# Token-major projections in a hybrid conv / gated-linear-attention / sliding-window trunk

## The chip, the cores and the metric

The kernel runs on one core of one Trainium2 chip. It is one program that takes all inputs from device memory and writes the result there. The metric is the device time of one execution in microseconds (us). TensorE (PE) multiplies, VectorE (DVE) and ScalarE (ACT) do the elementwise work, SyncE (SP) issues the weight loads. The engines run their own instruction streams and meet at semaphores.

## The reference

Two layers over 512 tokens with model width 1024, float32 throughout. Cut to what matters:

```
u = rms_norm(x, norm1_w)
cx, cb, cc, gq, gk, gv, gr, ga, sq, sk, sv, gates = split(u @ w_in)
# widths 512 512 512 256 256 512 512 16 512 128 128 3072
ya = cb * (conv3(cc * cx) + conv_b)                       # short convolution
b  = cumsum per chunk of 64 of log_sigmoid(ga @ wa2 + ba) / 16
o  = causal GLA of (q*exp(b), k*exp(-b)), v, state carried over 8 chunks
yb = rms_norm(o per head of 128, onorm_w) * silu(gr)
q, k = rms_norm per head of 64, rope on the first 16 of 64
yc = softmax with a sink over a window of 128, 8 query heads, 2 kv heads
x  = x + (sum_g sigmoid(gate_g) * (y_g @ w_branch_g)) @ w_o
h  = rms_norm(x, norm2_w)
x  = x + relu(h @ w_up)^2 @ w_down
```

## The kernel before

Activations lie with features on partitions: `xT` is eight tiles of 128 features by 512 tokens. Each fp32 product of a large matrix is done as three products of float32r values: a tensor is split into a rounded high part and the rest (`uh`, `ul` for the normed activations, `wh`, `wl` for weights, `yh`, `yl` for the branch outputs and the hidden layer), and high by high, high by low and low by high are added up in PSUM (`products`, lines 405 to 412).

The work is cut into **units**. A unit gives 128 output features for all 512 tokens in one PSUM bank (`acc0` to `acc3` in turn): 8 tiles of 128 input features, 3 products each, so 24 products with the weights stationary and 512 tokens streaming. A layer has 32 numbered projection units (one of them a void), then 48 units of gates and branch outputs, 8 of w_o and 64 of the MLP. Weights come in slabs of 256 columns (two units, 1 MB) into two buffers `raw`. Each unit's weights are split by ACT (`split_high`, line 658: copy to float32r) and then DVE (`split_low`, line 854: subtract), three units ahead (`AHEAD`), into four buffers. `split_high` of unit n waits until unit n-4 is done.

The projection stage of a layer follows a written list of words, `SEQUENCE` (line 60), that PE, ACT and DVE walk in the same order, each doing its own part of a word and skipping words in which it has none. A word that is the name of a unit is that unit: on ACT and DVE it first does the split for the unit three further on (line 75: at the word itself, or, where an SC lies between, right behind the previous unit's word), and then takes the finished bank away. The others are the small steps of the branches, which use the other four banks in turn (`FILLS`): NSUM and NROW (the row norm and its spread over the partitions), ZA, ZB and X (the forget gate and its exponentials), KT, VT, VS (transposes of keys and values to token-major), ATT, KV, GO (attention within a chunk, the states, the output of GLA), QSUM, QW, QN (the QK-norm: squares summed on PE by products with a block of ones, the factors made into rows by transposes, then scaling and rope on DVE with features on partitions), SC, SM, PT, PV (scores, softmax, transposes of the probabilities, weighted values), OSUM and ON (the output norm of GLA, done as the QK-norm). The four words cb, which come late in the old order and last in the new one, take three conv taps and a product on DVE (line 997), a copy to `yh` on ACT, and `conv_low` on DVE. The old list ends with the four words gr (input gate of the GLA output).

Lines that the prediction touches: 60 (order), 75 (place of splits), 458 (`rows`), 540 and 548 (sums of squares on PE), 555 and 490 (transposes), 526 and 530 (GO), 514 (KV), 574 (SC), 592 and 595 (PV), 663 and 857 (splits), 722 and 731 (ACT: copy of the conv output, zeroing of `mixed`), 772 and 779 (exps and scaling), 785 (copy of transposed probabilities), 792 and 1153 (high and low part of PV's output), 888, 1002 to 1011 (conv), 895 (`rsqrt`), 1048 to 1054 (ZB), 1128 to 1138 (SC on DVE).

Of the kernel before, what the change touches and what calls it, by code (L numbers as in the profile page):

```python
# [16 lines left out]
D_MODEL, SEQ, DEPTH = 1024, 512, 2  # L17
P = 128
# [11 lines left out]
for _name, _n in SIZES.items():  # L30
# [4 lines left out]
UNIT_NAMES = (["ga", "void"] + [f"gq{i}" for i in range(2)] + [f"gk{i}" for i in range(2)]  # L35
              + [f"sq{i}" for i in range(4)] + ["sk0", "sv0"] + [f"gv{i}" for i in range(4)]
              + [f"cx{i}" for i in range(4)] + [f"cc{i}" for i in range(4)]
              + [f"cb{i}" for i in range(4)] + [f"gr{i}" for i in range(4)])
UNIT = {n: i for i, n in enumerate(UNIT_NAMES)}
PROJ_UNITS = len(UNIT_NAMES)  # L40
# [32 lines left out]
SPLIT_AT, SPLIT_WITHIN = {}, {}  # L73
_previous = 0
for _n, _word in enumerate(SEQUENCE):
    if _word in UNIT:
        _early = any(w.startswith("SC") for w in SEQUENCE[_previous + 1:_n])
        if _word in ("gr1", "gr2", "gr3"):
            SPLIT_WITHIN[_previous] = UNIT[_word]
        else:  # L80
            SPLIT_AT[_previous + 1 if _early else _n] = UNIT[_word]
        _previous = _n
# [35 lines left out]
ROPE_SWAP = [(i + ROPE_HALF) % (2 * ROPE_HALF) if i < 2 * ROPE_HALF else i for i in range(32)]  # L120
# [8 lines left out]
def hybrid_trunk(nc, x, positions, params, w_in, gla_wa2, w_branch, w_o, w_up, w_down, norms, consts, gmask, out):  # L129
# [3 lines left out]
    with ctx:  # L133
# [36 lines left out]
        cu = at("conv_u", 72, [4, SEQ])  # L170
        sm = [at(f"probs{i}", (94, 76)[i], [4, 2 * P]) for i in range(2)]
        pT = at("probs_keys", 78, [2, 4, P])
        yo = at("gla_o", 80, [4, SEQ])
        gt = at("gate_tanh", 80, [4, SEQ])
        sq = at("swa_q", 84, [4, SEQ])
        pos_i = at("positions_i", 84, [SEQ], i32)
        kd = at("swa_k_twice", 88, [2, SEQ])
        vd = at("swa_v_twice", 90, [2, TT, 2, SWA_DIM])
        cosT = at("rope_cos", 92, [SEQ])
        sinT = at("rope_sin", 93, [SEQ])  # L180
        ct = at("conv_y", 94, [SEQ])
        T3 = at("temps", 95, [3, SEQ])
        T = [T3[:, i, :] for i in range(3)]
        rs_sq = T[2]
        nacc = at("norm_sum", 98, [SEQ])
        rs = at("rsqrt_rows", 99, [SEQ])
        gaT = at("gla_a", 64, [SEQ])
        rs2 = at("rsqrt_rows_mlp", 94, [SEQ])

        sqr = at("squares", 76, [4, SEQ])  # L190
        sqk = at("squares_k", 98, [SEQ])
        sqo = [at(f"squares_o{i}", (54, 55, 58, 59)[i], [SEQ]) for i in range(GLA_HEADS)]
        conv = [at(f"conv_taps{i}", (98, 96)[i], [SEQ]) for i in range(2)]
        wide = [at(f"norm_columns{i}", (72, 73, 74, 83, 75)[i], [TT, 2, SWA_DIM]) for i in range(5)]
        cst = at("consts", 100, [N_CONST])
        o = 100 * TILE + 4 * N_CONST
        gm = nc.alloc_sbuf_tensor_at("gla_mask", [P, P], i32, offset=BASE + o + (-o) % 64)
        o = o + (-o) % 64 + 512
        par = nc.alloc_sbuf_tensor_at("params", [P, N_PARAMS], f32, offset=BASE + o)
        o += 192  # L200
        wa2 = nc.alloc_sbuf_tensor_at("wa2", [GLA_RANK, 256], f32, offset=BASE + o)
        o += 1024
        small = nc.alloc_sbuf_tensor_at("small", [P, 64], f32, offset=BASE + o)
        o += 256
        nw = nc.alloc_sbuf_tensor_at("norm_weights", [P, 2 * DEPTH * KT], f32, offset=BASE + o)
        o += 128

        stat = nc.alloc_sbuf_tensor_at("stat", [P, 4, TT * HEADS_Q], f32, offset=BASE + o)
        o += 16 * TT * HEADS_Q
        stat_i = nc.alloc_sbuf_tensor_at("stat_bits", [P, TT * HEADS_Q], i32, offset=BASE + o)  # L210
        ident, ones, blk = cst[:, 0:P], cst[:, CC["ones"]:CC["ones"] + 1], cst[:, CC["blk"]:CC["blk"] + 2]
        scanm = cst[:, CC["scan"]:CC["scan"] + SEQ]
        swam = cst[:, CC["swam"]:CC["swam"] + 2 * P]
        invf, sign = cst[:, CC["invf"]:CC["invf"] + 1], cst[:, CC["sign"]:CC["sign"] + 1]

        neg4, d4, sum4, es4, den4 = ([small[:, 8 * i + 4 * j:8 * i + 4 * j + 4] for j in range(2)] for i in range(5))
        m4, qn8, one_col, zero_col = small[:, 40:44], small[:, 44:45], small[:, 45:46], small[:, 46:47]
# [4 lines left out]
        def sem(name):  # L222
# [9 lines left out]
        (par_free, hi_done, lo_done, unit_done, bank_full, ready0, ga_ready, z_biased, softplus_ready,  # L232
         b_ready, gla_exps, gla_qk, gv_ready, sv_ready, vT_ready, kendT_ready, att_ready,
         states_ready, yo_ready, yo_sq, swa_raw, swa_sq, stat_ready, wide_ready, swa_roped, vs_ready, y_val,
         y_hi, yconv_ready, ygla_ready, gr_scaled, gr_tanh, pv_hi, yswa_ready, scores_ready, exps_ready, den_ready,
# [3 lines left out]
         par_free hi_done lo_done unit_done bank_full ready0 ga_ready z_biased softplus_ready b_ready  # L239
         gla_exps gla_qk gv_ready sv_ready vT_ready kendT_ready att_ready states_ready yo_ready  # L240
         yo_sq swa_raw swa_sq stat_ready wide_ready swa_roped vs_ready y_val y_hi yconv_ready ygla_ready
         gr_scaled gr_tanh pv_hi yswa_ready scores_ready exps_ready den_ready probs_ready pprev_ready pcur_ready
         gate_scaled gate_ready mixed_done mx_hi mx_ready x_odd x_upd x_sq x_acc u_hi u_ready relu_ready hid_val
         hid_hi hid_ready angle_ready sines_ready out_copied""".split())
# [1048 lines left out]
```

## Time and profile before

| | |
|---|---|
| median of 3 runs | 1733.09 us (1728.52 to 1734.94) |
| profiled execution | 1730.09 us, span 1728.3 us |
| busy, share of the span | PE 98%, weight loads 80%, DVE 56%, ACT 36% |
| chain that ended last, by engine | PE 81%, DVE 9%, ACT 4%, DVEq 3%, issue 2% |
| products L410, L411, L412 on `uh`, `ul` | 1392 each, 550.7, 544.6 and 544.7 us busy |
| weight splits L857 (DVE), L663 (ACT) | 310.0 and 266.0 us busy for 253 of 128x1024 |
| device memory | 147.87 MB read, mean 87 GB/s |

A span is measured from the first to the last event of the one execution that the profiler took. Busy times of PE overlap, because a product's end is modelled and the next one starts before it; distances between starts say what a product costs. A row of a timeline is: start in us, duration in us, engine, line, operation, output <- inputs, shapes, count, and in brackets the idle time before it with what ended it. A PE instruction on plain float32 appears as two rows' worth of count: one product with 128 or more streaming float32 columns is counted as two, a transpose as one.

### The profile page before, as it was taken

The numbers are of one execution on the slowest core, as the hardware profiler recorded it, in microseconds if no ns is written. First come the engines' busy times: TensorE is split into PE (matmuls) and PEld (weight loads), VectorE is DVE, ScalarE is ACT, GpSimd is POOL, SyncE is SP. The second block draws the span as 40 slices with busy tenths as digits, with TensorE's granted clock in tenths as the row PEclk, the third lists the DMA queues.
The fourth block names the chain that finished last, engine by engine and source line by source line (L and its number), as shares of the span: only waits on it lengthen the run. The fifth ranks groups of instructions, "written<-read, shape, count | busy, mean of one in ns | idle before, by whom it ended". The sixth has DMA issues, their size and how long they took to land.

```text
span 1728.3 us, 22648 instructions
## 1 busy us (share of the span) xinstructions
PE 1687.9 (98%) x7728; PEld 1377.5 (80%) x7728; DVE 959.3 (56%) x1399; ACT 614.2 (36%) x951; POOL 0.2 (0%) x4
## 2 busy tenths in 40 slices
PE   5999999999999999999999999999999999999997
PEld 4787778888888888888878876788888888888886
DVE  6567466544665445454655756664455654444456
ACT  5424444322334232323343344342233432323232
POOL 0000000000000000000000000000000000000000
PEclk9999999999999999999999989999999999999999
DMA  5221112332332323232222102132222333332321
GB/s 159 81 74 50 49 49 74 119 100 73 97 122 98 98 97 98 93 101 86 86 75 90 58 25 74 49 103 93 97 97 98 98 100 95 98 97 97 97 97 50
DMA packets 142806, 151.04 MB, mean 87 GB/s; under 512 B 5984, under 2 KB 135296, under 8 KB 142720
## 3 DMA queue, kind: packets, MB, share of 16 engines
q1 hardware_dynamic: 142288, 149.63, 27.0%
q8 instruction: 44, 0.72, 0.2%
q10 hardware_dynamic: 432, 0.34, 0.1%
q14 instruction: 42, 0.34, 0.1%
HBM read 147.87 MB, written 2.10 MB: 87 GB/s over the span
## 4 chain that ended last, share of the span: by engine, by line
PE 81%; DVE 9%; ACT 4%; DVEq 3%; issue 2%; ACTq 1%; DMA 0%
PE acc L410 26%; PE acc L411 25%; PE acc L412 25%; DVE wl L857 2%; ACT wh L663 2%; ACTq L709 1%; PE bank L514 1%; DVE conv_taps L1005 1%; PE bank L540 1%; ACT probs L772 1%; DVE small L1132 1%; DVEq L1131 1%; PE bank L574 0%; PE bank L548 0%; PE bank L530 0%
## 5 line engine op out<-in xcount | busy, mean ns | idle before, releaser
L410 PE MATMUL acc<-uh,wh 128*128 128x512 f32 (+1 forms) x1392 | 550.7, 396 | 5.1 <-DVE wl L857 4.9
L412 PE MATMUL acc<-uh,wl 128*128 128x512 f32 (+1 forms) x1392 | 544.7, 391 | 0.0
L411 PE MATMUL acc<-ul,wh 128*128 128x512 f32 (+1 forms) x1392 | 544.6, 391 | 0.0
L857 DVE TENSOR_TENSOR wl<-raw,wh 128x1024 fp32r<-128x1024 f32 x253 | 310.0, 1225 | 119.3 <-ACT wh L663 96.6
L663 ACT ACTIVATE wh<-raw 128x1024 fp32r<-128x1024 f32 x253 | 266.0, 1053 | 297.6 <-PE acc L412 271.5
L410 PE MATMUL acc<-yh,wh 128*128 128x512 f32 (+1 forms) x832 | 323.9, 389 | 0.6 <-DVE yl L1163 0.6
L411 PE MATMUL acc<-yl,wh 128*128 128x512 f32 (+1 forms) x832 | 323.7, 389 | 0.0
L412 PE MATMUL acc<-yh,wl 128*128 128x512 f32 (+1 forms) x832 | 323.7, 389 | 0.0
L410 PEld LDWEIGHTS acc<-uh,wh 128*128 128x128 f32 (+1 forms) x1392 | 261.4, 188 | 65.8 <-issue 9.2
L412 PEld LDWEIGHTS acc<-uh,wl 128*128 128x128 f32 (+1 forms) x1392 | 261.2, 188 | 57.8 <-issue 0.7
L411 PEld LDWEIGHTS acc<-ul,wh 128*128 128x128 f32 (+1 forms) x1392 | 261.7, 188 | 55.1 <-issue 1.0
L410 PEld LDWEIGHTS acc<-yh,wh 128*128 128x128 f32 x832 | 156.2, 188 | 33.8 <-DVE yl L1163 1.5
L412 PEld LDWEIGHTS acc<-yh,wl 128*128 128x128 f32 x832 | 156.2, 188 | 32.7
L411 PEld LDWEIGHTS acc<-yl,wh 128*128 128x128 f32 x832 | 156.2, 188 | 32.2
L1225 DVE TENSOR_TENSOR temps<-acc,rsqrt_rows_mlp 128x512 f32<-128x512 f32 x64 | 44.3, 692 | 124.6 <-PE acc L412 124.6
L1214 DVE TENSOR_TENSOR temps<-temps 128x512 f32<-128x512 f32 x64 | 44.3, 692 | 124.0 <-ACTq L823 123.5
L822 ACT ACTIVATE temps<-acc 128x512 f32<-128x512 f32 x64 | 38.4, 600 | 171.8 <-PE acc L412 171.8
L802 ACT ACTIVATE gate_tanh<-gate_tanh 128x512 f32<-128x512 f32 x48 | 30.4, 633 | 183.2 <-DVEq L1178 183.2
L1177 DVE TENSOR_TENSOR gate_tanh<-acc,rsqrt_rows 128x512 f32<-128x512 f32 x48 | 33.1, 690 | 88.2 <-PE acc L412 87.7
L1216 DVE TENSOR_TENSOR yl<-temps,yh 128x512 fp32r<-128x512 f32 x64 | 44.3, 693 | 44.7 <-ACT yh L825 44.7
L672 ACT ACTIVATE uh<-xT,norm_weights 128x512 fp32r<-128x512 f32 x40 | 28.9, 723 | 109.2 <-DVEq L1229 56.9
L857 DVE TENSOR_TENSOR wl<-raw_branch,wh 128x512 fp32r<-128x512 f32 x48 | 33.3, 693 | 56.1 <-ACT wh L663 55.7
(162 smaller groups left out, 1054.4 us busy)
## 6 DMA issues: line engine op xcount, KB each, us to landing
raw<-in_w_in_dram SPq DMA_DIRECT2D x54, 1024.0 KB, 5.2
raw<-in_w_up_dram SPq DMA_DIRECT2D x32, 1024.0 KB, 5.3
raw<-in_w_down_dram SPq DMA_DIRECT2D x32, 1024.0 KB, 4.9
raw_branch<-in_w_branch_dram SPq DMA_DIRECT2D x12, 1024.0 KB, 5.0
raw<-in_w_o_dram SPq DMA_DIRECT2D x8, 1024.0 KB, 5.0
x_tokens<-in_x_dram SPq DMA_DIRECT2D x4, 512.0 KB, 7.3
out_dram<-x_tokens SPq DMA_DIRECT2D x4, 512.0 KB, 2.7
consts<-in_consts_dram SPq DMA_DIRECT2D x1, 384.0 KB, 9.1
```

The lines of the kernel that those rows point to most:

```text
L410: nc.tensor.matmul(acc[b][0:m, :], h[:, k, :], right_h(k), start=k == 0, stop=False)
L411: nc.tensor.matmul(acc[b][0:m, :], h[:, k, :], right_l(k), start=False, stop=False)
L412: return nc.tensor.matmul(acc[b][0:m, :], lo[:, k, :], right_h(k), start=False, stop=k == n - 1)
L663: nc.scalar.activation(split_view(wh, base, pos), raw_view(base, pos), ACT.Copy).then_inc(hi_done, 2 if base == 0 and pos == 0 else 1)
L672: nc.scalar.activation(uh[:, k, :], xT[:, k, :], ACT.Copy, scale=weight).then_inc(u_hi, 1)
L802: nc.scalar.activation(gt[:, pos % 4, :], gt[:, pos % 4, :], ACT.Tanh, scale=0.5).then_inc(gate_ready, 1)
L822: nc.scalar.activation(T[pos % 2], a[:], ACT.Relu).then_inc(free, 1)
L857: V.tensor_tensor(split_view(wl, base, pos), raw_view(base, pos), split_view(wh, base, pos).bitcast(f32), ALU.subtract).then_inc(lo_done, ...
L1177: V.tensor_tensor(gt[:, pos % 4, :], a[:], rs[:], ALU.mult).then_inc(free, 1)
L1214: V.tensor_tensor(t, t, t, ALU.mult).then_inc(hid_val, 1)
L1216: V.tensor_tensor(yl[:, pos, :], t, yh[:, pos, :].bitcast(f32), ALU.subtract).then_inc(hid_ready, 1)
L1225: V.tensor_tensor(T[2], a[:], rs2[:], ALU.mult).then_inc(free, 1)
```

## The change

The projections of the values (gv), of q, k and v of the window attention (sq, sk with sv), of the forget gate's low-rank input (ga) and of the GLA output gate (gr) change sides: the activations `uh`, `ul` (128 features by 128 tokens) are stationary, and two rows of weight tiles stream, 512 columns wide (272 for sk, sv and ga together, called kva). Such a unit (`token_unit`) covers two of the eight input tiles and all four token tiles; four units in a row add up in all four banks, and the fourth leaves each bank with 128 tokens on partitions. Norm factors are then per-partition scalars, squares are summed along the free axis, and rope works on 16 of 64 columns. What needs features on partitions is transposed back: AT (ga), KD (k), QT (q), YT (GLA output). QSUM, QW, QN, VT, VS, OSUM and ON fall away; QS, QM, QR, OS and YG on DVE replace them. The GLA output is token-major (GO has two words for two halves of the tokens). PV, the scores and the sinks group heads so that both kv heads are used at once, in the two column halves of the array. The order of the words is new.

```diff
-SEQUENCE = """ga NSUM gq0 NROW gq1 ZA gk0 ZB gk1 sq0 sq1 X0 X1 sq2 sq3 KT0 KT1 ATT0 sk0 ATT1 sv0 QSUM gv0 QW
-VS0 QN4 gv1 VT0 QN0 gv2 VT1 QN1 KV0 gv3 VT2 SC0 QN2 cx0 VT3 GO0 SM0 SC1 cx1 ATT2 GO1 PT0 SM1 SC2
-KV1 QN3 cx2 ATT3 GO2 PV0 PT1 SM2 SC3 cx3 GO3 PV1 PT2 SM3 cc0 OSUM PV2 PT3 SC4 cc1 SM4 SC5 ON0
-cc2 PV3 PT4 SM5 SC6 ON1 cc3 PV4 PT5 SM6 SC7 ON2 cb0 PV5 PT6 SM7 ON3 cb1 PV6 PT7 cb2 PV7 cb3 gr0
-gr1 gr2 gr3""".split()
+SEQUENCE = """gq0 NSUM gq1 NROW gk0 gk1 kva0 kva1 kva2 kva3
+sq0 AT sq1 ZA sq2 sq3 QS gv0 QM ZB gv1 QR X0 KD QT0 gv2 X1 QT1 gv3 QT2 QT3 KT0 KT1
+gr0 SC0 ATT0 gr1 SM0 ATT1 KV0 gr2 PT0 SC1 KV1 gr3 PV0 SM1 GO0
+cx0 PT1 SC2 GO1 cx1 PV1 SM2 OS cx2 PT2 SC3 YG0 cx3 PV2 SM3 YG1 YT0 cc0 PT3 SC4 YT1 cc1 PV3 SM4 YT2
+cc2 PT4 SC5 YT3 cc3 PV4 SM5 cb0 PT5 SC6 cb1 PV5 SM6 cb2 PT6 SC7 cb3 PV6 SM7 PT7 PV7""".split()
...
+            def token_unit(l, pos):
+                part = pos % 4
+                cols = KVA_COLS + GLA_RANK if is_kva(0, pos) else 2 * SLAB_COLS
...
+                for t in range(TT):
+                    if part == 0:
+                        pe.wait_ge(acc_free[t], l * (UNITS // 4) + pos // 4 + 1)
+                    s = slice(t * P, (t + 1) * P)
+                    for row in range(2):
+                        k = 2 * part + row
+                        nc.tensor.matmul(acc[t][:, 0:cols], uh[:, k, s], h[:, row, 0:cols], start=k == 0, stop=False)
+                        nc.tensor.matmul(acc[t][:, 0:cols], ul[:, k, s], h[:, row, 0:cols], start=False, stop=False)
+                        last = nc.tensor.matmul(acc[t][:, 0:cols], uh[:, k, s], lo[:, row, 0:cols], start=False,
+                                                stop=k == KT - 1)
...
+                    elif kind in ("KD", "QT"):                                   # PE
+                        slot = SWA_HEADS if kind == "KD" else 2 * i
+                        b = open_bank(l, word)
+                        pe.wait_ge(q_roped, l + 1)
...
+                    elif kind == "YT":                                           # PE
+                        b = open_bank(l, word)
+                        pe.wait_ge(ytok_ready, l * 2 + 2)
...
                         elif kind == "cb":                                       # ACT
-                            act.wait_ge(y_val, l * 8 + i + 1)
-                            nc.scalar.activation(yh[:, i, :], conv[i % 2][:], ACT.Copy).then_inc(y_hi, 1)
-                        elif kind == "gr":
...
+                            act.wait_ge(conv_val, l * 4 + i + 1)
+                            nc.scalar.activation(yh[:, i, :], conv[i % 2][:], ACT.Copy).then_inc(conv_hi, 1)
                             nc.scalar.activation(mixed[:, 2 * i:2 * i + 2, :], zero_col.unsqueeze(2).broadcast_to([P, 2, SEQ]),
                                                  ACT.Copy)
...
+                        elif word == "sq3":                                      # DVE
+                            for t in range(TT):
+                                a, free = acc[t], acc_free[t]
+                                dve.wait_ge(sq_sq, l * 4 + t + 1)
+                                V.tensor_reduce(ssq[:, t, 0:SWA_HEADS]..., sqr[:, t % 2, :]..., AX.X, ALU.add)
+                                V.tensor_tensor(qt[:, t, 0:SWA_HEADS, :]..., a[:]..., par[:, PC["qn"]:...]..., ALU.mult)
...
+                    elif kind == "QS":                                           # DVE: factors of 40 head rows
+                        for t in range(TT):
+                            V.tensor_scalar(ssq[:, t, :], ssq[:, t, :], rsq64[:, t:t + 1], EPS, ALU.mult, ALU.add)
+                        V.drain()
+                        inverse_root(ssq..., fq..., stat[:, 2, :], stat_i[:])
...
+                    elif kind == "QM":
+                        V.tensor_tensor(qt[:], qt[:], fq[:].unsqueeze(3).broadcast_to([P, TT, HEADS_Q, SWA_DIM]), ALU.mult)
+                    elif kind == "QR":
+                        V.tensor_tensor(rot[:, :, :, 0:ROPE_HALF], x2, heads(nsin8, ROPE_HALF), ALU.mult)
+                        V.tensor_tensor(rot[:, :, :, ROPE_HALF:2 * ROPE_HALF], x1, heads(sin8, ROPE_HALF), ALU.mult)
+                        V.drain()
+                        V.tensor_tensor(both, both, heads(cos16, 2 * ROPE_HALF), ALU.mult)
+                        V.drain()
+                        V.tensor_tensor(both, both, rot[:], ALU.add)
+                        V.drain().then_inc(q_roped, 1)
...
+                    elif kind == "YG":
+                        for t in (2 * i, 2 * i + 1):
+                            for h in range(GLA_HEADS):
+                                V.scalar_tensor_tensor(out=o, in0=o, scalar=fo[:, t, h:h + 1], in1=rg[t][:, h, :],
+                                                       op0=ALU.mult, op1=ALU.mult)
+                        V.drain().then_inc(ytok_ready, 1)
...
-                    for pos in (0, 2):
+                    for pos in range(AHEAD):
                         split_high(0, 0, 0, pos)                                 # and split_low, ahead of layer 0
```

SP loads gq0's slab ahead of `raw_ga`, `params` and `wa2` (before: behind them). The slabs of token units are 4 tiles of 512 columns (256 for kva) instead of 8 tiles of 256.

## Rows read from the trace of the kernel before

**Rows 1.** Windows, both projection stages: length, busy time (count) by engine, clock, DMA
```profile
24.13:278.00 253.87, 248.24 (x1230) 195.39 (x1231) 160.15 (x294) 110.09 (x213) 0.00 (x0) 0.97 0.22 67
867.56:1125.20 257.64, 249.89 (x1231) 198.77 (x1231) 156.47 (x290) 107.94 (x209) 0.00 (x0) 0.97 0.20 62
```

**Rows 2.** Timeline of PE in a projection unit, every third product
```profile
276.27 0.39 PE L410 MATMUL acc<-uh,wh 128*128 128x512 f32 x1
...
276.95 0.39 PE L410 MATMUL acc<-uh,wh 128*128 128x512 f32 x1
```

**Rows 3.** Timeline of PE, 32 of QSUM's 40 instructions
```profile
93.35 3.63 PE L540 MATMUL bank<-consts,squares 128*128 128x2 f32 x32
```

**Rows 4.** Timeline of PE, two transpose groups and KV behind them
```profile
117.61 0.60 PE L490 MATMUL bank<-consts,v_features 128*128 128x128 f32 x4
118.05 0.60 PE L555 MATMUL bank<-consts,norm_columns 128*128 128x128 f32 x4
119.02 2.53 PE L514 MATMUL bank<-gla_v_tokens,gla_k_end_tokens 64*64 64x128 f32 x32 [0.38 <-ACTq L751]
```

**Rows 5.** Timeline of PE, states in GO, scores of two banks and of one
```profile
137.54 1.77 PE L530 MATMUL bank<-gla_q,gla_states 64*128 64x64 f32 x14
139.15 1.13 PE L574 MATMUL bank<-swa_k_twice,swa_q 64*128 64x256 f32 x8
...
150.34 1.13 PE L574 MATMUL bank<-swa_k_twice,swa_q 64*128 64x256 f32 x4
```

**Rows 6.** Timeline of PE, the two products of one PV
```profile
231.91 1.02 PE L592 MATMUL bank<-probs_keys,swa_v_twice 128*128 128x512 f32 x2
232.76 1.02 PE L595 MATMUL bank<-probs_keys,swa_v_twice 128*128 128x512 f32 x2
```

**Rows 7.** Groups by line, a step of the reciprocal root on 40 columns
```profile
L909 DVE SCALAR_TENSOR_TENSOR stat<-stat 128x40 f32<-128x40 f32 x3 | 0.6, 201 | 0.2
```

**Rows 8.** Timeline of DVE, first and last operation of ZB
```profile
55.85 1.23 DVE L1048 SCALAR_TENSOR_TENSOR gla_k_in<-gla_b,gla_exp_b 128x1024 f32<-128x1024 f32 x1 [0.17 <-issue]
...
59.56 1.23 DVE L1054 TENSOR_TENSOR temps<-gla_b 128x1024 f32<-128x1024 f32 x1
```

**Rows 9.** Timeline of ACT and DVE over cb1 and PV6
```profile
239.32 1.06 ACT L663 ACTIVATE wh<-raw 128x1024 fp32r<-128x1024 f32 x1 [0.27 <-issue]
240.41 1.23 DVE L857 TENSOR_TENSOR wl<-raw,wh 128x1024 fp32r<-128x1024 f32 x1 [2.06 <-ACT wh L663]
241.73 0.69 DVE L888 TENSOR_TENSOR yl<-conv_taps,yh 128x512 fp32r<-128x512 f32 x1
...
245.44 0.69 DVE L1011 TENSOR_TENSOR conv_taps<-acc,conv_taps 128x512 f32<-128x512 f32 x1
...
246.99 0.77 ACT L792 ACTIVATE yh<-bank 64x256 fp32r<-64x256 f32 x2
247.86 0.86 DVE L1153 TENSOR_TENSOR yl<-bank,yh 64x256 fp32r<-64x256 f32 x2 [1.73 <-ACT yh L792]
```

**Rows 10.** Timeline of ACT and DVE: SM, SC's start, exps first and last, PT's copy
```profile
225.60 1.71 ACT L779 ACTIVATE probs<-probs,small 128x256 f32<-128x256 f32 x4 [1.04 <-DVEq L1145]
225.86 1.29 DVE L1128 TENSOR_TENSOR probs<-bank,consts 128x512 f32<-128x512 f32 x2 [0.33 <-issue]
...
229.07 0.51 ACT L772 ACTIVATE probs<-probs,small 128x256 f32<-128x256 f32 x1 [1.77 <-DVEq L1139]
...
231.06 0.19 ACT L774 ACTIVATE small<-small 128x4 f32<-128x4 f32 x1
...
235.74 0.60 ACT L785 ACTIVATE probs_keys<-bank 128x512 f32<-128x512 f32 x1
```

**Rows 11.** Groups by line, ACT zeroing two tiles of `mixed`
```profile
L731 ACT ACTIVATE mixed<-small 128x1024 f32<-128x1024 f32 x1 | 1.0, 1042 | 0.0
```

**Rows 12.** Windows of PE around an idle time: length, busy (count), clock, DMA, GB/s
```profile
211.00:213.00 2.00, 0.46 (x6) 1.00 0.00 0
...
214.00:216.00 2.00, 2.00 (x8) 0.65 0.00 0
```

More of the change, by code:

```diff
@@ L34 @@
 SLAB_COLS = 256
[L35 to L38, printed above, removed]
+UNIT_NAMES = ([f"gq{i}" for i in range(2)] + [f"gk{i}" for i in range(2)]
+              + [f"{kind}{i}" for kind in ("kva", "sq", "gv", "gr") for i in range(4)]
+              + [f"{kind}{i}" for kind in ("cx", "cc", "cb") for i in range(4)])
 UNIT = {n: i for i, n in enumerate(UNIT_NAMES)}
+TOKEN_KINDS = ("kva", "sq", "gv", "gr")
+KVA_COLS = 256
 PROJ_UNITS = len(UNIT_NAMES)
@@ L193, in hybrid_trunk @@
[L193 to L200, printed above, removed]
+        cu = at("conv_u", 100, [4, SEQ])
@@ L201, in hybrid_trunk, with after @@
+        conv = [at(f"conv_taps{i}", (98, 94)[i], [SEQ]) for i in range(2)]
+        o = 106 * TILE
+        def after(name, shape, dt=f32):
+            nonlocal o
+            t = nc.alloc_sbuf_tensor_at(name, [P] + shape, dt, offset=BASE + o)
+            o += -(-4 * int(np.prod(shape)) // 64) * 64
+            return t
+        cst = after("consts", [N_CONST])
+        gm = after("gla_mask", [P], i32)
+        par = after("params", [N_PARAMS])
         wa2 = nc.alloc_sbuf_tensor_at("wa2", [GLA_RANK, 256], f32, offset=BASE + o)
@@ L202, in hybrid_trunk @@
         o += 1024
[L203 to L211, printed above, removed]
+        raw_ga = after("raw_ga", [KT, GLA_RANK])
@@ new lines, in _ @@
+                        for c in range(4 * i, 4 * i + 4):
+                            to = slice(GLA_CHUNK * (c % 2), GLA_CHUNK * (c % 2 + 1))
+                            for pair in range(2 if c else 0):
+                                at_o = slice((c // 2 % 2 * 2 + pair) * P, (c // 2 % 2 * 2 + pair + 1) * P)
+                                for odd in range(2):
+                                    r = GLA_DK * odd
+                                    last = nc.tensor.matmul(both[odd][to, at_o],
+                                                            gq[r:r + GLA_DK, pair, c * GLA_CHUNK:(c + 1) * GLA_CHUNK],
+                                                            S[r:r + GLA_DK, pair, c - 1, :], start=False,
+                                                            stop=c % 4 >= 2 and pair == 1)
+                                    if c % 4 == 3 and pair == 1:
+                                        last.then_inc(bank_full, 1)
+                    elif kind == "YT":
@@ new lines, in _ @@
+                        pe.wait_ge(qT_ready, l * 5 + 3 + 2 * half)
+                        both = [open_bank(l, word + part) for part in "ab"]
+                        first = 0 if n else P
+                        for j in range(2):
+                            for odd in range(2):
+                                r = SWA_DIM * odd
+                                last = nc.tensor.matmul(
+                                    both[odd][:, j * 2 * P + first:(j + 1) * 2 * P],
+                                    sq[r:r + SWA_DIM, 2 * half + j, n * P:(n + 1) * P],
+                                    kd[r:r + SWA_DIM, (n - 1) * P + first:(n + 1) * P], start=True, stop=True)
+                                if j == 1:
+                                    last.then_inc(bank_full, 1)
@@ L950, in _ @@
                 if k == 5:
-                    for pos in (0, 2):
+                    for pos in range(AHEAD):
                         split_low(0, 0, 0, pos)
```

647 lines of the change are left out of this document (330 added, 317 removed).

## The prediction, made before the changed kernel ran

> **What bounds the kernel now.** I read the busy shares first: TensorE 98%, DVE 56%, so only two things can move the time: what TensorE has to do, and what makes it stand. Then the table of windows for the stretch that the change rewrites, the projection and branch stage, from the first projection matmul to the first gate matmul. It lasts 253.9 us in layer 0 and 257.6 us in layer 1; TensorE is busy for 248.2 and 249.9 of them, so it stands for 5.6 and 7.8, and the granted clock averages 0.97 in both [rows 1]. The rest (gates, w_o, MLP) keeps its instructions and I leave it unchanged. Then TensorE's timeline for what each small group costs, and last DVE's and ACT's timelines, because they feed those groups.
>
> **TensorE's work, per layer.** The unit of account is the start-to-start distance, since ends are modelled. A 512-column product of the stream takes 0.227 us (three in 0.68) [rows 2], a unit of 24 takes 5.44.
> Removed: three units (ga, sk0, sv0), 16.3; the 40 instructions of QSUM and 32 of OSUM at 0.11 each [rows 3], 7.9; 14 transpose groups (VT, VS, QN, ON) at 0.43, the distance of two of them [rows 4], 6.0; 14 PV products, each two instructions of 0.43 [rows 6], 12.0; 56 state instructions of GO at 0.115 (14 of them take 1.61 us until the next group starts) [rows 5], 6.4. Together 48.6.
> Added: four kva units, 96 products of 272 columns. No row has that size. A product can cost no more than 0.227 and no less than a small instruction with full weights, 0.12 [rows 2, 5]; with the stream's time per column it is 0.13, and I take that: 12.5. Ten transpose groups (AT, KD, QT, YT), 4.3. The states now have 64-column weights in four quarters of the array, as KV has: 0.08 [rows 4], 4.3. PV is twice as many products, half as wide, in two column halves: serially the same 12.0; if the halves run side by side 6.0. That they can is seen on row halves: four SC instructions (one bank) take 1.13 us and eight (two banks, other rows of the array) also 1.13 [rows 5]. I take 6.0. Together 27.1.
> Net 21.5 less; I use 21. The bounds: 15.9 without the side-by-side PV, 6.6 if kva costs a full row too, 24 at best with the pairs of ATT and SC that now alternate.
> The Trainium skill ("TensorEngine Tiling (Array Packing)", Key Properties) says that changing the tiling mode drains TensorE. This speaks against GO and PV, which now use quarter tiles and column halves. The trace bounds it: from the start of a full-size transpose group to KV on quarter tiles 0.97 us pass, of which 0.43 are the group and 0.38 a wait for ACT, so 0.16 at most are left for the change [rows 4]. By the rule, with some 20 changes of mode added per layer, up to 3 us per layer would go and the time would be 1780; without it 1774.
>
> **The waits that this adds.** Here I walk the written order on each engine; in it a word of the sequence is done in the same order by all three, so whatever stands ahead of a step on ACT or DVE delays it. Split of a weight slab: ACT 1.06, then DVE 1.23 [rows 9].
> *KD.* TensorE does sq3, gv0, gv1 and then KD, which waits for the roped q and k. DVE cannot start before sq3 is done. Count from there. The four tiles (reduce 0.7 and multiply 0.7 each, partly during sq3): done at 4.6. QS: 4 scalings, 11 rsqrt steps at 0.27 (0.20 and a drain [rows 7]), 2 products: 9.0. Split of gv3: 10.3. QM, 2560 elements at the slope between 512 and 1024 elements (0.69 and 1.23 [rows 9]), 2.8: 13.2. ZB, 4.9 plus drains [rows 8]: 18.2. Now ACT does ZB's three exps of 1024 elements, 3.2, and only after them the split of the next unit, 1.1: 22.6. DVE's half of that split: 23.9. QR, two of 320 and two of 640 elements: 26.8. TensorE has had 11.4 us of work. Stall 15.4 us. A floor: without the wait for ACT and with the tiles quicker, 10.
> *YT0.* After cx3 TensorE has PV2 (0.9 or less), then YT0 waits for YG1. From the end of cx3: PV2 on TensorE, ACT 0.8, DVE 0.9 [rows 9], SM3 0.5, YG1 of 8 products of 128 columns, 2.4: ready 6.1 us after cx3. Stall 5.2.
> *The end of the stage.* Old and new differ most here: the cb words came with gr behind them and no SC; now SC5, SC6, SC7 stand between them and nothing follows. The cb step can be read off: split 239.32 to 241.6, conv_low, taps and the product 241.73 to 246.13, ACT's copy, PV's high part 246.99, its low part to 248.7 [rows 9]. Added between them are SC: DVE 3.2, ACT 2.2, SM on ACT 1.7 [rows 10], and the zeroing of `mixed`, 1.04, that moves from gr to cb [rows 11]. So from one conv_val to the next: ACT copy and zeroing 1.7, split high 1.1, low 1.3, SC 3.2, conv_low and taps 3.7, product 0.7: 11.7 us, where TensorE has 7.5 or 6.4 of work. Walked from the end of cb0's unit (0): conv_val of cb0 6.3 (SM5 and a split are ahead of it); PT5 copied (two of 0.6 [rows 10]) at 10.5, so PV5 waits 2.3; conv_val of cb1 18.0, PV5 low 21.4, SM6 23.6, so PT6 waits 7.2; conv_val of cb2 30.4, PT6 copied 34.5, PV6 waits 2.7; conv_val of cb3 42.1, PV6 low 45.5, SM7 47.7, so PT7 waits 12.8; PV7 waits 0.6 and the gates start at 50.1 instead of 24.2. Stall 25.9 us with 0.2 at PT5. A floor, if DVE had no arrears: 6 at PT7 alone (product, copy, zeroing, PV high and low, SM, less PV6) and some 4 ahead of it.
> *Small ones*: 0.5 at gv0, 0.5 at GO1 (both want a bank that a copy frees).
> Sum 47.5 us per layer, floor 24.
> The cover for everything else holds: splits are three units ahead; slabs for token units are loaded the same time ahead; SP now sends raw_ga, par and wa2 behind gq0's slab, needed two units later.
>
> **Clock.** TensorE stood most of the stretch from 211 to 213, and from 214 to 216 the granted clock was 0.65 instead of 1.00 [rows 12], so from 2.4 to 1.2 GHz, and some 1.7 us are lost each time. The old stage loses 0.03 of 254, 7.6 us, partly behind QSUM and OSUM, which go. Five long stalls cost about 8.5. I take 1 more per layer. The Trainium skill ("TensorE: Matmul & The Clock Gate", Why this matters for your kernels) says that idle gaps bring the clock back to half; the trace agrees with the number just given.
>
> **Start.** ACT and DVE do three splits instead of one and the small ga ahead of the last normed tiles: 1.8 and 2.2 us; the rope tables, now 32 elements wide, give some back to ACT at first. NSUM and all behind it 2 us later.
>
> **Sum.** Layer 0: -21 - 5.6 + 47.5 + 1 = +21.9. Layer 1: -21 - 7.8 + 47.5 + 1 = +19.7. Start +2. Together +43.6. The profiled execution took 1730.1 us (span 1728.3 and 1.8 around it); the median of three was 1733.1. Predicted 1730.1 + 43.6 = 1774 us.
>
> **Rivals.**
> *The chains are shorter, the work counts (other side).* Place: DVE between sq3 and KD, and at the four cb. If the stalls are at their floors (24 per layer), layer 0 is -1.6, layer 1 -3.8, start +2: 1727 us. It tips where the stalls per layer fall to some 25 us. For it: both floors come from the same rows; against: ACT's place in the order is written in the code, and each operation has its measured length.
> *No stall to speak of* (TensorE stays fed as now): -42 and about 6 of old waits: 1682 us. For it only that DVE is 56% busy; against it that KD must wait at least for sq3, QS, QM and QR, which alone take as long as gv0 and gv1.
> *The narrow products bring nothing*: kva at 0.227 and PV serial, 6.6 saved instead of 21: 1730.1 + 43.6 + 28.8 = 1803 us. For it: no row has 272 columns or column halves; against it [rows 4, 5].
> *Stalls in between*, some 36 per layer: 1751 us.
>
> **How the numbers follow.** Forecast 0.62 (own range 1758 to 1790); in between 0.14 (1742 to 1758); narrow products no gain 0.10 (1790 to 1810); floors 0.08 (1718 to 1742); no stalls 0.06. Within 0.5% (1724.4 to 1741.8; about what a measurement of this kernel can tell from no change) lies most of the fourth case and little else: 0.07. Faster 0.08, slower 0.85. The range 1741 to 1798 leaves out some 0.19.
>
> **What would show it.** Right: TensorE's waits headed by the KD transposes, about 15 us each layer, then the last PT groups and YT0; DVE and ACT alternating with short gaps over the last four cb units; kva products 0.13 us apart; the two halves of a PV within 0.43. Wrong: KD waits under 10 us, PT7 under 6, or the stage shorter than 254 us in spite of them. Wrong too if the gates or the MLP change by more than 2 us.

## The result, and the profile after

The changed kernel takes 1763.8 us (median of 4 runs, 1761.8 to 1764.7), the kernel before 1734.0 (1728.5 to 1736.2): a ratio of 1.0184 [1.0166, 1.0203]. The prediction was 1774 us, with a range of 1741 to 1798. Profile against profile it is 1764.3 - 1730.1 = +34.2 us where the sum said +43.6.

The same two windows as [rows 1], from the first projection product to the first gate product, columns as there:

```profile
23.65:298.26 274.61, 226.46 (x1192) 178.78 (x1192) 150.64 (x285) 117.47 (x242) 0.00 (x0) 0.90 0.20 62
889.32:1158.61 269.29, 222.15 (x1193) 176.45 (x1193) 145.42 (x279) 116.16 (x239) 0.00 (x0) 0.91 0.19 61
```

Layer 0's stage is 274.6 us long instead of 253.9 (+20.7), layer 1's 269.3 instead of 257.6 (+11.7): 32.4 of the 34.2 us. TensorE is busy for 21.8 and 27.7 us less, and stands for 48.2 and 47.1 us instead of 5.6 and 7.8. The granted clock fell from 0.97 to 0.90 and 0.91. Where it stands, from the waits of TensorE (us in total over both layers, times, the longest):

```profile
PE bank L636 <- ACT probs L852: 40.9, 6, 13.1
PE bank L556 <- DVEq L1151: 29.0, 2, 14.5
PE bank L615 <- DVEq L1194: 12.4, 2, 6.2
...
PE bank L644 <- ACTq L859: 7.8, 4, 2.3
PE bank L597 <- ACT probs_keys L858: 3.2, 2, 1.6
```

L636 is PT (the transposes of the probabilities), L556 is KD (the roped keys), L615 YT, L644 PV, L597 GO. All wait for DVE or ACT, though these two are busy for only about half of the stage (150.6 and 117.5 us of 274.6). How that can be is seen in DVE's and ACT's timelines (start, us, operation, the idle time ahead and what ended it). First KD's chain, DVE in layer 0; TensorE's last product of sq3 ends at about 88.7 us:

```profile
96.62 1.23 DVE L932 TENSOR_TENSOR wl_rows<-raw_branch,wh_rows 128x1024 fp32r<-128x1024 f32 x1
98.07 2.83 DVE L1138 TENSOR_TENSOR swa_qk_tokens<-swa_qk_tokens,factors_qk 128x2560 f32<-128x2560 f32 x1 [0.22 <-issue]
100.97 1.23 DVE L1117 SCALAR_TENSOR_TENSOR gla_k_in<-gla_b,gla_exp_b 128x1024 f32<-128x1024 f32 x1
...
104.68 1.23 DVE L1123 TENSOR_TENSOR squares<-gla_b 128x1024 f32<-128x1024 f32 x1
110.38 1.22 DVE L932 TENSOR_TENSOR wl_rows<-raw_branch,wh_rows 128x1024 fp32r<-128x1024 f32 x1 [4.48 <-ACT wh_rows L723]
111.75 0.49 DVE L1144 TENSOR_TENSOR rope_rotated<-swa_qk_tokens,rope_minus_sin 128x320 f32<-128x320 f32 x1
```

and ACT beside it:

```profile
105.94 1.06 ACT L816 ACTIVATE gla_exp_b<-gla_b 128x1024 f32<-128x1024 f32 x1 [13.26 <-DVE squares L1123]
...
109.30 1.06 ACT L723 ACTIVATE wh_rows<-raw_branch 128x1024 fp32r<-128x1024 f32 x1 [0.23 <-issue]
```

QM (98.07) is done at 100.9, and QR (111.75), which needs nothing but QM, starts 10.9 us later. In between stand ZB on DVE (100.97 to 105.9) and a split of which the written order puts ACT's half behind ZB's three exps: ACT idles 13.26 us for DVE, then DVE 4.48 us for ACT, and TensorE stands at KD all the while:

```profile
114.62 1.94 PE L556 MATMUL bank<-consts,swa_qk_tokens 128*128 128x128 f32 x8 [14.52 <-DVEq L1151]
```

At the end of the stage ACT shows the same pattern, from cb2's product to PT7:

```profile
276.95 1.04 ACT L802 ACTIVATE mixed<-small 128x1024 f32<-128x1024 f32 x1
...
283.96 0.51 ACT L845 ACTIVATE probs<-probs,small 128x256 f32<-128x256 f32 x1 [3.38 <-DVEq L1219]
...
288.54 0.63 ACT L801 ACTIVATE yh<-conv_taps 128x512 fp32r<-128x512 f32 x1 [2.42 <-DVEq L1091]
289.08 1.04 ACT L802 ACTIVATE mixed<-small 128x1024 f32<-128x1024 f32 x1
290.25 0.77 ACT L865 ACTIVATE yh<-bank 64x256 fp32r<-64x256 f32 x2
292.70 1.70 ACT L852 ACTIVATE probs<-probs,small 128x256 f32<-128x256 f32 x4 [1.69 <-DVEq L1225]
```

From one zeroing of `mixed` to the next 12.1 us pass; the forecast had 11.7 between two conv_val. From 276.95 to the scaling at 292.70 ACT is idle three times for DVE, and DVE waits in turn for the split and for PV's high part. PT7 starts only after that scaling:

```profile
268.84 1.97 PE L636 MATMUL bank<-consts,probs 128*128 128x128 f32 x8 [5.91 <-ACT probs L852]
279.94 1.38 PE L644 MATMUL bank<-probs_keys,swa_v 128*64 128x256 f32 x8 [1.61 <-ACTq L859]
294.46 1.97 PE L636 MATMUL bank<-consts,probs 128*128 128x128 f32 x8 [13.14 <-ACT probs L852]
```

Eight of these instructions take 1.09 us at a granted clock of 1.00 (PT5, at 244.22); here, after the wait, 1.97.

### The profile page after: what moved, and what is told of

It reads as the page before. It is cut to its first block, busy times and chain, and to the rows that moved or that the text cites. A ratio compares the mean times of both kernels' runs of the same rounds, so it can differ in the third digit from the quotient of the medians.

```text
span 1762.5 us, 22411 instructions
## 1 busy us (share of the span) xinstructions
PE 1639.2 (93%) x7656; PEld 1340.0 (76%) x7656; DVE 924.9 (52%) x1365; ACT 623.4 (35%) x1000; POOL 0.2 (0%) x4
## 4 chain that ended last, share of the span: by engine, by line
PE 77%; DVE 11%; ACT 4%; DVEq 3%; issue 2%; ACTq 2%; DMA 0%; SPq 0%
PE acc L448 23%; PE acc L449 23%; PE acc L450 23%; PE acc L475 2%; PE acc L476 2%; PE acc L477 2%; DVE wl L932 2%; ACT wh L723 1%; ACTq L768 1%; DVE small L1212 1%; DVEq L1211 1%; ACT probs L852 1%; DVE wl_rows L932 1%; DVE conv_taps L1084 1%; ACT probs L845 0%
## 5 line engine op out<-in xcount | busy, mean ns | idle before, releaser
L448 PE MATMUL acc<-uh,wh 128*128 128x512 f32 x1152 | 457.4, 397 | 8.7 <-DVE wl L932 8.1
L449 PE MATMUL acc<-ul,wh 128*128 128x512 f32 x1152 | 452.7, 393 | 0.0
L450 PE MATMUL acc<-uh,wl 128*128 128x512 f32 x1152 | 452.1, 392 | 0.0
L932 DVE TENSOR_TENSOR wl<-raw,wh 128x1024 fp32r<-128x1024 f32 x227 | 277.9, 1225 | 79.0 <-ACT wh L723 57.2
L448 PEld LDWEIGHTS acc<-uh,wh 128*128 128x128 f32 x1152 | 219.3, 190 | 62.4 <-issue 15.4
L450 PEld LDWEIGHTS acc<-uh,wl 128*128 128x128 f32 x1152 | 218.8, 190 | 46.3
L449 PEld LDWEIGHTS acc<-ul,wh 128*128 128x128 f32 x1152 | 219.3, 190 | 44.6
L475 PE MATMUL acc<-wh_rows,uh 128*128 128x512 f32 (+1 forms) x256 | 96.4, 376 | 0.3
L476 PE MATMUL acc<-wh_rows,ul 128*128 128x512 f32 (+1 forms) x256 | 94.1, 368 | 0.0
L477 PE MATMUL acc<-wl_rows,uh 128*128 128x512 f32 (+1 forms) x256 | 93.9, 367 | 0.0
```

What stands on the lines that cost most here:

```text
L448: nc.tensor.matmul(acc[b][:], h[:, k, :], right_h(k), start=k == 0, stop=False)
L449: nc.tensor.matmul(acc[b][:], h[:, k, :], right_l(k), start=False, stop=False)
L450: return nc.tensor.matmul(acc[b][:], lo[:, k, :], right_h(k), start=False, stop=k == n - 1)
L475: nc.tensor.matmul(acc[t][:, 0:cols], uh[:, k, s], h[:, row, 0:cols], start=k == 0, stop=False)
L476: nc.tensor.matmul(acc[t][:, 0:cols], ul[:, k, s], h[:, row, 0:cols], start=False, stop=False)
L477: last = nc.tensor.matmul(acc[t][:, 0:cols], uh[:, k, s], lo[:, row, 0:cols], start=False, stop=k == KT - 1)
```

## The experiments

Each was timed in three rounds against the kernel before on the same chip. The medians of before were 1731.6 us (QR, YT0, the zeroing, the row halves), 1732.4 (gv1, the scores, the orders together, the sums) and 1733.7 (the last two orders). All but one start from the changed kernel. Where a run is set against the change (1763.8 us, its before 1734.0), the two were timed on different chips, so differences of 2 or 3 us aren't told apart.

Some whole executions are split into three sums over slices of 1 us: the time that TensorE stands, the time lost to the clock (busy time times the missing share of the granted clock), and the rest, which is work at full clock. The work is 1673.0 us before, and 1614 to 1616 in the changed kernel and in every other order of its words; with the row halves undone it is 1617.0.

**QR ahead of ZB.** The order alone:

```diff
-QS gv0 QM ZB gv1 QR X0 KD
+QS gv0 QM QR gv1 ZB X0 KD
```

> Only the order of two words changes: QR (rope) goes ahead of gv1 and of ZB (forget gate sums and its three exps), so the order is QS gv0 QM QR gv1 ZB X0 KD. Theory of the chain (DVE and ACT do the words in order, KD waits for all that is written ahead of QR): DVE reaches the end of QR about 16 us after sq3 instead of 26, KD's wait falls from 14.5 to about 5 us in each layer, nothing new waits for ZB before KT0, and the time falls by some 19 us, to about 1745. Rival (DVE simply has too much work between sq3 and gv3, whatever its order): the wait only moves to KT0 or ATT0, and the time falls by less than 6 us.

Measured 1741.9 us (1739.4 to 1743.8), ratio to before 1.0054 [1.0033, 1.0075]: 22 us less than the change. Of its waits:

```profile
PE bank L556 <- DVEq L1151: 7.6, 2, 3.8
```

The wait at KD falls from 14.5 to 3.8 us a layer, 21.4 over both, and the time by the same: the order of two steps on DVE was two thirds of the loss (22.5 of 34.2 us, profile against profile).

**gv1 ahead of ZB.** The same place, with another edit: QR stays behind ZB, but the split that gv1's step carries goes ahead of ZB and its exps.

```diff
-QS gv0 QM ZB gv1 QR X0 KD
+QS gv0 QM gv1 ZB QR X0 KD
```

> Only gv1 goes ahead of ZB (QM gv1 ZB QR X0 KD): DVE still does ZB ahead of QR, but the split that stands at gv1 is no longer behind ZB's three exps on ACT. Theory: of the 14.5 us that KD waits, 4.3 are DVE waiting at that split for ACT (3.2 for the exps, 1.1 for the high part); KD waits for about 10.2 in each layer, the time falls by 8 to 9 us. Rival (DVE's own work is all that counts): KD's wait stays above 13.5 and the time within 2 us.

Measured 1756.3 us, ratio 1.0130 [1.0092, 1.0168], 7.5 less than the change:

```profile
PE bank L556 <- DVEq L1151: 20.4, 2, 10.2
```

The wait is the forecast 10.2. With the run before, the 14.5 us fall into three parts: some 4.3 that DVE loses to ACT's exps, 6.4 for ZB and the split that still stand ahead of QR here and not there, and 3.8 that neither order removes.

**YT0 behind cc0.**

```diff
-YG1 YT0 cc0 PT3 SC4 YT1
+YG1 cc0 YT0 PT3 SC4 YT1
```

> Only YT0 goes one unit later, behind cc0. Theory: its wait of 6.2 us per layer is the time DVE needs for PV2's low part, SM3 and YG1 while TensorE has nothing to do; behind cc0 (5.4 us) it shrinks to under 1.5 us and the waits at the end of the stage stay at 24.4 us: 10 to 12 us less in all, about 1753. Rival: DVE is in arrears by then anyway, and what YT0 gives back PT6 and PT7 take: these grow by 5 us per layer and the time stays within 3 us of 1764.

Measured 1756.4 us, ratio 1.0138 [1.0108, 1.0167]: 7.4 less, where 10 to 12 were expected. Of its waits:

```profile
PE bank L636 <- ACT probs L852: 41.4, 6, 13.1
...
PE bank L625 <- DVE yl L1198: 7.1, 2, 3.6
...
PE bank L615 <- DVEq L1194: 1.1, 2, 0.5
```

The wait at YT0 goes (12.4 to 1.1), but SC4 now waits 3.6 us a layer for the bank that YT0 frees later: part of the stall had only moved. The PT waits at the end stay (41.4 against 40.9); those at PV fall from 7.8 to 5.4.

**The zeroing of `mixed` at cc** instead of cb: on ACT, one line moved.

```diff
 act.wait_ge(conv_val, l * 4 + i + 1)
 nc.scalar.activation(yh[:, i, :], conv[i % 2][:], ACT.Copy).then_inc(conv_hi, 1)
+elif kind == "cc":
 nc.scalar.activation(mixed[:, 2 * i:2 * i + 2, :], zero_col ...)
```

> Only the zeroing of mixed (1.04 us on ACT) moves from the four cb words to the four cc words. Theory (at the end of the stage ACT and DVE wait for each other in turn, so that each ACT operation of the cb words lengthens the chain, though ACT is busy for 35% only): 1.0 us less at each of the four cb, the waits of PT and PV at the end fall from 24.4 to about 20.5 us per layer, the time by 7 to 8 us, to about 1756. Rival (the end is bound by what DVE has to do): ACT's operation is no part of it and the time stays within 2 us.

Measured 1756.6 us, ratio 1.0134 [1.0106, 1.0162]: 7.2 less, as forecast. The PT waits fall from 40.9 to 36.8, the PV waits from 7.8 to 3.4. An operation of 1.04 us on an engine that is half idle cost 0.9 us each of the eight times, because it stood in the chain between DVE and ACT.

**The later scores earlier.** From SC4 on the scores, and what follows from them, stand further ahead, and cb2 and cb3 carry nothing:

```diff
-cx0 PT1 SC2 GO1 cx1 PV1 SM2 OS cx2 PT2 SC3 YG0 cx3 PV2 SM3 YG1 YT0 cc0 PT3 SC4 YT1 cc1 PV3 SM4 YT2
-cc2 PT4 SC5 YT3 cc3 PV4 SM5 cb0 PT5 SC6 cb1 PV5 SM6 cb2 PT6 SC7 cb3 PV6 SM7 PT7 PV7
+cx0 PT1 SC2 cx1 PV1 SM2 GO1 cx2 PT2 SC3 OS cx3 PV2 SM3 SC4 cc0 PT3 SM4 SC5 YG0 cc1 PV3 PT4 SM5 SC6
+cc2 PV4 PT5 SM6 SC7 YG1 cc3 PV5 PT6 SM7 YT0 YT1 cb0 PV6 PT7 YT2 YT3 cb1 PV7 cb2 cb3
```

> Only the words behind GO0 get another order: the last scores SC7 are done between cc2 and cc3 instead of between cb2 and cb3, with one SC per unit from cx3 on, and the YG and YT words go with them; the four cb stand alone at the end, as in the kernel before. DVE, ACT and TensorE do the same operations. Theory: the waits of the end (24.4 us per layer) and YT0's (6.2) come from SC and cb being on the same chain; they fall to under 5 us together, the low clock behind them goes too, and the time falls by 50 to 60 us, to about 1707. Rival (behind cx0 DVE has nearly as much work as TensorE, about 80 of 90 us, so it stays in arrears in any order): the waits move to the SC and PT words between cx3 and cc3, and the time stays above 1735.

Measured 1721.3 us, ratio 0.9932 [0.9906, 0.9958]: 42.5 less than the change, and faster than before. Of its waits:

```profile
PE bank L625 <- DVE yl L1233: 13.1, 2, 6.5
PE bank L615 <- DVE yl L1233: 11.8, 4, 5.6
...
PE bank L636 <- ACT probs L852: 5.7, 4, 2.0
```

The PT waits fall from 40.9 to 5.7 over both layers, but a new one of 6.5 us at a score and 5.6 at a YT come up, both for a bank that PV's low part frees late. The stall at the end was thus a matter of where the scores stood, not of how much there is to do; the forecast of 1707 held the removal and not what came in its place. Over the whole execution TensorE stands for 88.6 us instead of 123.3, and the loss to the clock falls from 24.2 to 16.8: a sixth of the gain is the clock's.

**Orders together.** The tail of the scores, the zeroing at cc, QR ahead of ZB, and KD one unit later (`QS gv0 QM QR gv1 ZB X0 gv2 KD QT0 X1 gv3`):

> The order of the run before (scores early), with QR ahead of gv1 and ZB, KD and QT0 one unit later (behind gv2), and the zeroing of mixed at cc. Theory: the added waits go nearly all (46.7 us per layer to under 7), the smaller work of TensorE stays: the stage is about 228 us in layer 0 and 224 in layer 1 against 253.9 and 257.6 before, and the time is 1730 - 26 - 34 = 1670 to 1680. Rival: what DVE and ACT must do in this stage does not fit beside the smaller work; 1695 or more.

Measured 1709.3 us, ratio 0.9864 [0.9828, 0.9899]; a miss, since 1670 to 1680 was forecast. TensorE still waits, mostly for banks:

```profile
PE bank L625 <- DVE yl L1234: 15.2, 2, 7.6
PE bank L615 <- DVE yl L1234: 10.0, 4, 4.6
...
PE bank L563 <- ACT swa_q L827: 9.1, 3, 4.6
...
PE bank L556 <- ACT swa_k L827: 5.4, 2, 2.7
```

KD itself is ready in time, but the copy of its bank on ACT stands behind ZB's exps, so the bank comes free late. And a round of scores takes DVE 11.2 us (from the one subtraction at 204.72 to the next at 215.97) where TensorE has one unit of 5.4 and its small groups.

**The same with the zeroing back at cb:**

> The run with all orders changed, but with the zeroing of mixed back at the four cb, where no scores stand any more. In that run a score word comes back on DVE every 11.2 us (scores 3.4, exps on ACT 2.2, the zeroing 1.0, split high and low 2.4, PV and SM 1.6 and gaps) where TensorE has some 8.2 us of work. Theory: the zeroing is again a link of the chain, now at cc; without it the rounds shorten by 1.0 each and the waits at SC, PT and YT fall by 3 to 4 us per layer, the time by 6 to 8 us, to about 1702. Rival: the waits come from banks alone, which DVE frees late for its own reasons; within 2 us of 1709.

Measured 1706.4 us (1705.2 to 1707.6), ratio 0.9838 [0.9818, 0.9858]: 2.8 less than with it at cc, where 6 to 8 were expected. The two runs were on different chips and the intervals of their ratios overlap; the profiled executions differ by 0.9 us. So in the new order the place of the zeroing no longer matters in a way that these runs could tell. This is the lowest time that I have, 1.6% ahead of the kernel before and 3.3% ahead of the change.

**A third order**, with ZB behind gv3, GLA's steps later, the scores one per unit, YG and YT at cb, and other tiles under the second convolution buffer:

> A third order of the same words: ZB and its exps only behind gv3 (so that the copies of KD, QT0 and QT1 on ACT are not behind the wait for DVE's ZB), GLA's words one unit later, scores SC2 to SC7 spread over cx0 to cc2 with a pause at cx2 and cc0/cc3, YG0 and YG1 behind the last scores, YT words between the cb units, zeroing at cb (and the second conv buffer at a place that nothing else uses then). Theory: with a score round of some 10 us given 8.2 us of work on the average but pauses between, the waits of the stage fall from 20.4 us in layer 0 to under 10 and the time to 1685 to 1695. Rival: DVE and ACT in turn are full whatever the order: 1705 or more.

Measured 1710.4 us, ratio 0.9858 [0.9836, 0.988]: the time that the rival gave. The waits have other names (SC 4.9 at the longest, PV 3.6, KV and KT 2.8). Over the whole execution TensorE stands a little less than in the order before (69.9 against 72.5 us), but loses more to the clock (23.4 against 18.1), so the shorter waits brought nothing. That DVE and ACT are full whatever the order, as the rival has it, isn't shown; whether an order exists that leaves TensorE no waits stays open.

**Row halves in turn or not.** The change also lets ATT and SC alternate between the upper and the lower half of the array. Undone here:

```diff
-for t in range(TT):
-    for odd in range(2):
+for odd in range(2):
+    for t in range(TT):
```

> Only the order of the products within ATT and SC goes back to one half of the array's rows first, then the other, as the kernel before has it; all else as changed. It tests why TensorE's work fell by more than I forecast. Theory: products on alternating row halves run side by side, in ATT 32 instructions per layer at 0.07 us instead of 0.14; undone it costs 2.3 us per layer at ATT and 0 to 2.5 at SC (part of SC lies ahead of waits at the end of the stage, which take it up): 4 to 9 us more in all, about 1770. Rival: the instructions were only measured at another granted clock, the order of the halves does nothing: within 2 us.

Measured 1763.4 us, ratio 1.0172 [1.0143, 1.0201]: no change in time; a miss, I had expected 4 to 9 more. ATT in this kernel, where the next group begins 1.64 us later:

```profile
143.60 1.71 PE L572 MATMUL bank<-gla_q,gla_k_in 64*128 64x128 f32 x16
145.24 2.02 PE L583 MATMUL bank<-gla_v_tokens,gla_k_end_tokens 64*64 64x128 f32 x26
```

and in the changed one, where it begins after 1.09 us:

```profile
143.41 1.16 PE L572 MATMUL bank<-gla_q,gla_k_in 64*128 64x128 f32 x16
144.50 2.56 PE L583 MATMUL bank<-gla_v_tokens,gla_k_end_tokens 64*64 64x128 f32 x32
```

The turns are worth 0.55 us a group for ATT and nothing for SC (7.4 against 7.6 us a layer). It doesn't reach the time, since ATT is followed by stalls whose ends DVE and ACT set: over the whole execution the work is 2.1 us more (1617.0 against 1614.9) and TensorE stands 2.1 us less (121.2 against 123.3).

**Before, with few of the sums.** On the kernel before, 32 of QSUM's 40 and 24 of OSUM's 32 instructions are left out, to see what these narrow sums (one or two columns each) cost there.

```diff
-for i in range(5):
+for i in (4,):
...
-for h in range(GLA_HEADS):
+for h in (GLA_HEADS - 1,):
```

> The kernel before the change, with 32 of QSUM's 40 instructions and 24 of OSUM's 32 left out (only the sums of the k heads and of the last GLA head are computed; the norm factors of the others take what is in the bank). It tests the share of TensorE's smaller work that I undersized: layer 1 gave back 27.7 us where I forecast 20. Theory: behind these one-column products the granted clock falls to half, so they cost 6.2 us per layer themselves and 1.7 to 4 more by the clock: 16 to 20 us less in all. Rival: the clock falls for another reason, 12.4 us less.

Measured 1721.7 us, ratio 0.9941 [0.9922, 0.9959]: 10.7 us less, where 16 to 20 were expected. TensorE's work at full clock falls by 12.7 us (1673.0 to 1660.3), which for the 112 instructions left out is 0.113 each, the price of [rows 3]. (In these profiles every float32 product counts as two instructions, also one of one or two columns: QSUM's 40 are 20 products.) TensorE stands 4.1 us more, mostly at SC, where the waits for DVE rise from 3.3 to 8.2 us. The loss to the clock hardly changes in all (15.0 to 13.7 us), but it moves: 8.5 to 3.4 around layer 1's stage (850 to 1200 us), 6.5 to 10.3 in the first 300 us. So these sums don't set the clock by themselves.

## Why the prediction was right, and where its sizes were off

*The stalls: right.* The sum of the new waits was forecast at 47.5 us a layer; TensorE stands for 48.2 and 47.1. One by one, for layer 0: KD 14.5 (forecast 15.4), YT0 6.2 (5.2), PT5 to PT7 1.38 + 5.91 + 13.14 = 20.4 (0.2 + 7.2 + 12.8 = 20.2), PV5 and PV6 2.26 + 1.61 = 3.9 (with PV7 5.6), GO1 1.6 (0.5), gv0 none (0.5). Their cause, the written order on DVE and ACT, is shown for KD (14.5 to 3.8 by putting QR first), for YT0 (6.2 to 0.5, though 3.6 came back at SC4), and for the tail (20.5 to 2.9 by moving the scores). That these removals paid nearly in full (QR first: 21.4 us of wait, 22 of time; the zeroing: 8.5 and 7.2) says that the stage's end follows TensorE alone.

*TensorE's work: right in sign, too small.* To part work from clock I added up, over slices of 1 us, busy time times the missing share of the clock. Before, 6.5 and 8.4 us are lost in that way in the two layers; after, 13.3 and 9.6. What is left as work at full clock is 241.8 and 241.5 before, 213.2 and 212.6 after: 28.6 and 28.9 us less, where the term was 21. (The prediction's bounds hold slips that change nothing: 21.5 less 6.0 is 15.5 and not 15.9, with kva at a full row 6.2, and 56 states at 0.08 are 4.5.) TensorE's groups of layer 1 with their count and busy us, first in the kernel before:

```profile
L574 PE MATMUL bank<-swa_k_twice,swa_q 64*128 64x256 f32 x48 | 11.0, 421 | 2.2 <-DVE yl L1153 1.6 <-DVE gla_att L1068 0.6
L514 PE MATMUL bank<-gla_v_tokens,gla_k_end_tokens 64*64 64x128 f32 x64 | 7.2, 349 | 0.4 <-ACTq L751 0.4
L530 PE MATMUL bank<-gla_q,gla_states 64*128 64x64 f32 x56 | 7.1, 275 | 0.0
L504 PE MATMUL bank<-gla_q,gla_k_in 64*128 64x128 f32 x32 | 4.6, 285 | 0.0
```

and in the changed one:

```profile
L644 PE MATMUL bank<-probs_keys,swa_v 128*64 128x256 f32 x56 | 9.6, 450 | 4.1 <-ACTq L859 4.0
...
L625 PE MATMUL bank<-swa_k,swa_q 64*128 64x256 f32 x48 | 7.5, 435 | 0.0
L583 PE MATMUL bank<-gla_v_tokens,gla_k_end_tokens 64*64 64x128 f32 x64 | 5.1, 275 | 0.0
...
L605 PE MATMUL bank<-gla_states,gla_q 64*64 64x128 f32 x56 | 2.2, 278 | 0.0
L572 PE MATMUL bank<-gla_q,gla_k_in 64*128 64x128 f32 x32 | 2.2, 278 | 0.0
```

The states went from 7.1 to 2.2 (forecast 6.4 to 4.3): I took KV's 0.08 an instruction, but with row halves in turn and other column quarters it is 0.04. ATT fell by 2.4, which I had kept for the best case only; with the order undone 1.3 of that remain. SC fell by 3.5 here, which I had not in the sum at all. Its order isn't the reason, as the experiment shows. The rows of the kernel before show one: a pair of banks issued together takes 1.13 us, and a pair that a wait parts takes 1.13 twice:

```profile
1016.33 1.13 PE L574 MATMUL bank<-swa_k_twice,swa_q 64*128 64x256 f32 x4
1017.77 1.13 PE L574 MATMUL bank<-swa_k_twice,swa_q 64*128 64x256 f32 x4 [0.31 <-DVE yl L1153]
...
1049.45 1.14 PE L574 MATMUL bank<-swa_k_twice,swa_q 64*128 64x256 f32 x8
```

Three of the six full pairs of this layer are parted so, which makes 3.4 us; in the changed kernel none is. KV fell by 2.1 in layer 1 alone, where it had run at a low clock before. The narrow products were right: kva 0.125 us apart (forecast 0.13), and the two column halves of PV side by side, here 1.02 us from PV's eight instructions to the next group:

```profile
221.88 1.08 PE L644 MATMUL bank<-probs_keys,swa_v 128*64 128x256 f32 x8
222.90 0.66 PE L615 MATMUL bank<-consts,gla_o 128*128 128x128 f32 x4
```

Serially they would be the 1.71 of two full ones [rows 6, doubled]; the forecast was half of that, 0.85. The rival "narrow products bring nothing" falls with these two rows. The cost of changing modes doesn't fall with them. Less work is left than forecast, but the gains at ATT, SC and the states would hide it, and the rows show something: four transposes take 0.43 us until the next transposes in the same mode [rows 4], and 0.53 until a score on 64 rows:

```profile
152.59 0.60 PE L636 MATMUL bank<-consts,probs 128*128 128x128 f32 x4
153.12 1.13 PE L625 MATMUL bank<-swa_k,swa_q 64*128 64x256 f32 x8
```

A PV of four instructions takes 0.58 us until the next group (162.34 to 162.92) and one of eight 1.02, so 0.44 for four and 0.14 once. An estimate from these rows is 0.1 to 0.15 us a change, 2 to 3 us a layer for some 20 more of them; no run tests it.

*The clock: near in layer 1, too small in layer 0.* I took 1 us a layer; it was 6.8 and 1.2 more. The forecast charged five long stalls with 8.5 and credited 7.6 of old losses. By the slices, KD, YT0, PV5, PT6 and PT7 cost 10.1 and 9.6 us in the two layers, and GO1, PT5 and PV6 nothing; the old losses were 6.5 and 8.4. In layer 1 these two errors nearly cancel, by luck. Layer 0 loses 3.2 us more in its first 14 us: 1.5 at its first products, behind a wait of 7.6 (before: 1.4, behind 4.9), and 1.7 at the eight instructions of NSUM and behind them, where the kernel before lost nothing. So in layer 0 a work term too small by 7.6 and a clock term too small by 5.8 nearly cancel (+20.7 against +21.9), and that the layer's time was forecast so closely is luck; in layer 1 only the first is off (+11.7 against +19.7). That is where the 9.4 us between forecast and profile lie: 1.2 in layer 0, 8.0 in layer 1 and 0.2 outside. The start was put in the wrong place: the stage begins 0.5 us earlier, not 2 later, and 1.5 us came between the two stages, 0.8 behind the second. Those 3.2 us at its start are nearly all that layer 0 loses to the clock above layer 1 (13.3 against 9.6); why the clock fell at NSUM only in the changed kernel isn't settled.

## What to carry to other kernels

Engines that are half idle can hold up a third for 47 us a layer when each serves a written order that hands the work to and fro: before moving a step, walk the words between the product and the consumer on every engine in turn, and charge each operation of the others that stands in the way. When such a change loses, change the order before giving up the change: here the same arithmetic went from 1.8% slower to 1.6% faster by moving words, and of the waits that one move took away a part came back as waits for banks. Size small groups by the start of the next group, with row and column halves in turn, and part the work from the clock before comparing busy times.

## What the runs showed of the hardware

Instructions on quarter tiles that alternate between row halves and change their columns start 0.04 us apart (32 of GO's states in 1.09 us, 177.15 to 178.24), against 0.08 in KV's order and 0.115 for the old states, which use 64 rows by all 128 columns and stay in one row half [rows 5]. The order of row halves matters to ATT (128 columns, 1.09 against 1.64 us for 16 instructions) and not to SC (256 columns).

The granted clock falls in the idle time itself and is low when the work comes back. Windows of TensorE: length, busy, granted clock, DMA share and GB/s:

```profile
284.00:294.00 10.00, 0.00 (x0) 0.50 0.00 0
294.00:298.00 4.00, 3.54 (x16) 0.50 0.00 0
298.00:300.00 2.00, 2.00 (x7) 0.58 0.00 0
```

At 0.50 it is at 1.2 of 2.4 GHz. In the kernel before it also fell in layer 1 in stretches almost without idle time, with many small products (938 to 944 us, busy throughout, 0.50 to 0.55). Taking out most of the narrow sums moved such stretches from layer 1 to layer 0. What sets the clock there is open.
